# S5 in four batches: the rotation tables of the last batch, made in batch 3 instead of at the end of batch 1

### What is the reference?

```python
def s5_mix(u, h0_re, h0_im, W):
    ...
    mag = jnp.exp(lr * dt)
    ar, ai = mag * jnp.cos(li * dt), mag * jnp.sin(li * dt)
    ...
    A_re, A_im, H_re, H_im = lax.associative_scan(
        _complex_affine_combine, (a_re, a_im, bu_re, bu_im), axis=1)
    hr = H_re + A_re * h0r - A_im * h0i
    hi = H_im + A_re * h0i + A_im * h0r
    y = (jnp.einsum('btgp,gnp->btgn', hr, W['s5_c_re'].astype(F32))
         - jnp.einsum('btgp,gnp->btgn', hi, W['s5_c_im'].astype(F32))
         + W['s5_d'].astype(F32) * uf)
    y = jax.nn.gelu(y).reshape(B_, T, D_B)
    out = y * jax.nn.sigmoid(y @ W['s5_w_glu'].astype(F32) + W['s5_b_glu'].astype(F32))
```

### What does the change do?

The call that makes the rotation tables of batch 3 moves from the end of batch 1 to batch 3, behind its matrix tiles and the copy of the output powers, and ahead of the wait for `left`. Its six operations and its buffers are the same.

```diff
@@ vector_s5, in the loop over q @@
             stt(m.Tm[:, gg, :], m.ident[:, :], DC[:, g:g + 1], banks[:, 4 + gg // 4, (gg % 4) * P:(gg % 4) * P + P], M, A,
                 *([("tm_made", q)] if gg == 7 else []))
         cp(m.carry, m.CAp[:, :, 8:16, :].rearrange("p g j n -> p g (j n)"))
+        if q == 3:
+            rotations(3)
         if q < 3:
             output_powers(q + 1)
             ve.wait_ge(*when("ety_turned", q))
...
         tt(m.Hs[:, :, 1:129], m.Hs[:, :, 1:129], m.q3, S)
         cp(m.hfin[:, gs], m.Hs[:, :, 128], ("h_states", q), *([("s5_states",)] if q == 3 else []))
-        if q == 1:
-            rotations(3)
```

### What does the profiler show before the change?

How to read it: one execution, slowest core, us unless ns; L and a number is a source line. 1 busy time by engine, 2 the same in 40 slices (tenths; PEclk the granted TensorE clock), 3 DMA queues, 4 the chain that set the end, 5 groups by cost and what they waited for, 6 DMA issues and landing times.

```text
span 2333.1 us, 45922 instructions; the slowest of 8 cores (2311.5 to 2333.1 us)
## 1 busy us (share of the span) xinstructions
PE 2164.8 (93%) x19695; PEld 1878.8 (81%) x19695; DVE 1196.1 (51%) x2312; ACT 703.4 (30%) x1295; POOL 73.6 (3%) x133
## 2 busy tenths in 40 slices
PE   6999999898888987899999999999999999999897
PEld 4556666666566876598999999999999799888897
DVE  3235655666654987425544554455445883442412
ACT  5434543544434223313211211111111422332100
POOL 1000000000001200000000000000000000111000
PEclk8899999999878999799999999999999999999888
DMA  9310300304222230030111111111111122325684
GB/s 286 89 37 20 93 28 20 119 20 129 92 95 85 65 99 12 19 120 26 55 54 37 37 55 55 37 37 55 55 37 37 37 73 86 114 91 172 187 265 144
DMA packets 150381, 185.11 MB, mean 79 GB/s; under 512 B 4494, under 2 KB 139061, under 8 KB 149924
## 3 DMA queue, kind: packets, MB, share of 16 engines
q1 hardware_dynamic: 142712, 162.06, 22.1%
q0 software_dynamic: 6576, 19.48, 2.7%
q10 hardware_dynamic: 892, 0.65, 0.1%
HBM read 176.02 MB, written 6.14 MB: 78 GB/s over the span
## 4 chain that ended last, share of the span: by engine, by line
PE 73%; DVE 13%; issue 7%; ACT 5%; ACTq 1%; POOL 0%; DVEq 0%; POOLq 0%
PE banks L976 71%; DVE x_buffer L1937 3%; PE banks L980 3%; DVE work L1931 2%; DVE mix_buffer L1931 2%; DVE w_lo L1931 2%; ACT work L2876 1%; DVE work L1937 1%; ACT L2876 1%; DVE h_buffer L1937 1%; ACT x_buffer L2876 1%; ACTq L2889 0%; ACT mix_buffer L2879 0%; DVE work L1940 0%; ACT modT L2876 0%
## 5 line engine op out<-in xcount | busy, mean ns | idle before, releaser
L1937 DVE SCALAR_TENSOR_TENSOR x_buffer<-banks,modT,x_buffer 128x684 f32<-128x684 f32 (+2 forms) x408 | 234.5, 575 | 137.1 <-PE banks L976 125.6
L1931 DVE TENSOR_TENSOR work<-work 128x64 f32<-128x64 f32 (+7 forms) x210 | 113.2, 539 | 310.1 <-ACT work L2876 304.5
L976 PE MATMUL banks<-h_hi,w_hi 128*128 128x342 f32 (+1 forms) x1152 | 247.9, 323 | 8.4 <-DVE h_lo L1937 5.7
L976 PE MATMUL banks<-h_hi,w_lo 128*128 128x342 f32 (+1 forms) x1152 | 247.5, 323 | 0.0
L976 PE MATMUL banks<-h_lo,w_hi 128*128 128x342 f32 (+1 forms) x1152 | 247.4, 323 | 0.0
L976 PE MATMUL banks<-h_buffer,weight_ring 128*128 128x342 f32 (+1 forms) x672 | 237.6, 489 | 7.0 <-DVE work L1937 4.0
L976 PEld LDWEIGHTS banks<-h_hi,w_hi 128*128 128x128 f32 x1152 | 195.9, 191 | 12.3 <-issue 8.4
L2876 ACT ACTIVATE work<-banks 128x256 f32<-128x256 f32 (+5 forms) x134 | 65.9, 492 | 444.6 <-PE banks L976 441.5
L976 PEld LDWEIGHTS banks<-h_hi,w_lo 128*128 128x128 f32 x1152 | 196.9, 191 | 0.0
L976 PEld LDWEIGHTS banks<-h_lo,w_hi 128*128 128x128 f32 x1152 | 196.1, 191 | 0.0
L976 PE MATMUL banks<-work 64*64 64x64 f32 (+5 forms) x3262 | 176.4, 260 | 14.5 <-DVE work L1931 6.6
(11 more groups left out here) (315 smaller groups left out, 3146.0 us busy)
## 6 DMA issues: line engine op xcount, KB each, us to landing
weight_ring<-in_w_ada SPq DMA_DIRECT2D x48, 1024.0 KB, 6.0
weight_ring<-in_w_up SPq DMA_DIRECT2D x32, 1024.0 KB, 5.5
weight_ring<-in_w_down SPq DMA_DIRECT2D x32, 1024.0 KB, 5.4
weight_ring<-in_diff_w_qkv SPq DMA_DIRECT2D x12, 1024.0 KB, 5.4
weight_ring<-in_w_out SPq DMA_DIRECT2D x8, 1024.0 KB, 6.2
weight_ring<-in_w_in_ab SPq DMA_DIRECT2D x12, 512.0 KB, 6.8
x_spill<-x_buffer SPq DMA_DIRECT2D x1, 4112.0 KB, 23.2
x_buffer<-x_spill SPq DMA_DIRECT2D x1, 4112.0 KB, 15.6
```

The costliest lines, as they stand in the source:

```text
L976: return nc.tensor.matmul(out, lhsT, rhs, start=start, stop=stop)
L1931: do(v.tensor_tensor(out, x, y, op), *steps)
L1937: do(v.scalar_tensor_tensor(out=out, in0=x, scalar=s, in1=y, op0=o1, op1=o2), *steps)
```

### What were the times without the change?

| what | value |
|---|---|
| median of 3 runs | 2337.19 us |
| the profiled execution's own time | 2334.84 us |
| span of its slowest core (core 5) | 2333.1 us |
| spans of the 8 cores | 2311.5 to 2333.1 us |
| PE busy, whole span | 2164.8 us (93%) |
| DVE (VectorE) busy, whole span | 1196.1 us (51%) |
| ACT (ScalarE) busy, whole span | 703.4 us (30%) |
| chain that ended last | PE 73%, DVE 13%, issue 7%, ACT 5% |
| 860 to 885 us, core 5 | DVE busy 21.95 us of 25, PE 22.17, granted clock 0.93 |
| 885 to 915 us, core 5 | DVE busy 25.83 us of 30, PE 20.21, granted clock 0.89 |
| 915 to 945 us, core 5 | DVE busy 17.45 us of 30, PE 20.24, granted clock 0.89 |

### Did it help?

About level: a run takes 0.21% less time than it did.

The changed kernel took 2333.29 us (median of 19 runs) against 2336.28 us for the kernel before (19 runs beside them). The ratio is 0.9979, with an interval of 0.9970 to 0.9988: 0.0021 x 2336.28 = 4.9 us less, 2.8 to 7.0 us by the interval. Runs disturbed by a slow die are left out of the ratio, and not of the medians.

The account below looks back on a forecast made before the run. The prediction took VectorE's table work at batch 1's end to be on S5's path, later stages held by TensorE. 4.6 + 2.7 - 0.1 = 7.2 us; 2337.2 - 7.2 = 2330.0 us, predicted 2330.3 us, range 2325.5 to 2335.5 us.

Parts of the forecast that it names:

- The first term: S5, end of batch 1: without the six table operations VectorE starts batch 2's tiles 4.6 us earlier, not 7.56, all kept.
- The last term: S5, batch 3: the tables need 7.56 us where VectorE waits 7.45 us for TensorE; cost 0.1 us, a tie.
- The second term: S5, batch 2: TensorE's gap shrinks to some 1.5 us; 84 matrix operations behind get the full clock, 2.74 us gained.

### Why was the prediction right in its time and wrong in one of its terms?

The main cause of the gain measured in the S5 stage is that 7.56 us of VectorE's work left the path at the end of batch 1. It is worth 4.6 us and not 7.56, since a wait of 2.96 us for TensorE's outputs takes its place. On cores at the full clock up to there the way from batch 1's tiles to batch 2's fell from 33.57 to 28.93 us; with the tables made at both places, at the end of batch 1 and in batch 3, it was back at 33.56 us; with two copies at the end of batch 1 it was 41.12 us, and the whole kernel took 1.0034 of the time before (1.0004 to 1.0064). Measured over the whole kernel the change gave 0.9979 (0.9970 to 0.9988), 4.9 us.

- **The first term, 4.6 us for the tables taken off the path: right.** VectorE's wait, the 11.7 us of tiles and power tables behind it, and the read with no idle time all came out as forecast (888.56 - 876.83 = 11.73 us). The products that the read needs were forecast to be ready just then; they closed at 887.96 us, 0.60 us early, because before the change they too had waited for VectorE's tiles (2.46 us).
- **The last term, a cost of 0.1 us in batch 3: right.** On seven of the eight cores the way from batch 3's tiles to its scan went from 15.81 to 15.95 us, and it was back at 15.80 us with the tables left out altogether. VectorE had 7.45 us of waiting there for 7.53 us of work.
- **The second term, 2.7 us from the clock in batch 2: the step that failed.** The prediction took it that once TensorE's gap shrinks from 6.01 us to about 1.5 us, as in batch 1, the matrix operations behind it run at the full clock. The gap was 1.98 us and on seven of eight cores the low level (1.2 GHz) came all the same: on the core shown 5.03 us for the 84 operations, 3.35 at the full clock. From batch 2's tiles to batch 3's 1.07 us were gained (29.78 to 28.71 us). The size of the term was read rightly: with the gap filled by unused products in the kernel before, the same operations took 3.35 us and batch 2 to 3 took 27.04 us in place of 29.78. That they would get it from a shorter gap was the error. Batch 1's gap of 1.48 us gave no warning, as the operations behind it ran at full speed on all eight cores before. But batch 0's gap, 3.63 or 3.64 us on every core, was followed by the full clock on five cores and by the low level on three (batch 0 took 27.03 or 27.04 us on the five and 28.28 to 28.48 on the three). That the length of a gap does not settle the clock behind it was to be read in the other cores' rows.
- **A term that the prediction lacked.** From batch 3's scan to the projection 1.65 us were won on core 5 (21.13 to 19.48 us): the 64 matrix operations of the outputs took 6.09 us in place of 6.68, as the clock rose earlier in them (granted clock 0.95 in place of 0.86), and the eight turns behind took 1.09 us in place of 1.97, as it fell again only after them: 1.00 during the turns, 0.50 from 938.2 us on, where the kernel before had 0.50 during the turns. That the second of these comes from the change is not shown: three cores of the kernel before had the turns at the full clock too (20.05 us for this stretch). It does not add to what batch 2 could win: with the short gap filled too, batch 2 gained its 1.67 us and this stretch went back to 21.32 us. On cores 4 and 5 the errors cancel, and the stage gained 100.29 - 93.07 = 7.2 us, just the sum forecast, by 4.6 + 1.1 - 0.1 + 1.6. That agreement is luck. Over the eight cores the stage gained 5.7 us, as on some of the others the low level fell on batch 1 or 3 (30.14 us for batch 1 to 2 on cores 1 and 2, 17.50 us for batch 3's tiles to the scan on core 0).
- **Whole time.** The median of 2333.29 us lies in the range forecast, 2325.5 to 2335.5 us, and 3 us above the 2330.3 us forecast (the sum gave 2330.0 us). The gain forecast, 7.2 us, is above the 7.0 us that the interval allows. The stages behind give nothing to explain: from the first `h_lo` to the start of the MLP's norm the mean of eight cores went from 137.04 to 137.50 us. Whether the rest of the difference between 5.7 and 4.9 us is more than noise is open; the interval covers both. The kernel with the tables made at both places has no measured ratio, so that the 4.6 us are the bulk of the 4.9 us of the whole kernel is read from the traces and not timed.

The low level's place is not tied to the code alone. The Trainium skill, TensorE: Matmul & The Clock Gate, Part 1, says that the clock gate judges TensorE's recent activity over stretches that run on freely and are not restarted with the kernel. This case's traces agree: in the changed kernel one and the same batch took 27.04 us on some cores and 29.88 us on others, and the same gap of 1.98 us was followed by the low level on seven cores and by the full clock on one.

### What carries over to other kernels?

Work taken off an engine's busy stretch is worth its length less the wait that appears in its place; look up when the next operation's other input is ready (here 7.56 us gave 4.6), and look for the slot where the work can go in the later wait of the same engine (here 7.45 us for 7.53). Don't book a gain from TensorE's clock because a gap gets shorter: see over all cores whether the clock behind one and the same gap already differs from core to core, and count such a gain over the whole stage, as the low level may only move on to a later stretch (here 1.67 us won in batch 2 and 1.84 us lost behind batch 3).

### What was not expected of the hardware?

- Behind a gap of 1.98 us in a part-idle stretch the low level came on seven of eight cores, and behind 6.01 us on all eight; on the eighth core the 1.98 us were followed by the full clock. With the 1.98 us filled but for 0.65 us the clock stayed up in the operations behind on the four cores that could be read (1.96 us in place of 2.96 for 64 matrix products).
- The clock so kept up came down later: the eight turns behind batch 3 then took 1.97 us in place of 1.09, and the stage stayed at 93.2 us, on the core at the full clock without filling too.
- With two copies of the tables at the end of batch 1, a gap of 10.02 us on TensorE was followed by products at 0.64 us a pair in place of 0.39. This low stretch fell where VectorE was the later engine, and four of eight cores were back at full speed for the operations that count. So 7.56 us more of VectorE's work made the stage only 3.1 us longer on these four.
